# Last feed forward: the seven products of each weight set reordered, four of them accumulating in one PSUM bank

## The diff under test

The products are numbered anew and their signs changed. Before, products 0 and 4 accumulated in bank 4, 2 and 5 in bank 6, 3 and 6 in bank 7; ScalarE copied product 0, and VectorE made two intermediates and three corners with five adds. Now products 0, 2, 4 and 5 accumulate in one bank (4 in even sets, 7 in odd ones); ScalarE copies the running value after 0, 2 and 4 to the corner's place, and the end of the chain is the fourth corner. VectorE adds product 1 (bank 5), product 3 and then product 3+6 (bank 6), three adds of a set. Product 0 of the next set runs before product 5 of this one. The three first weight operands that need no sum are 0, 1 and 5. The layout of h's high and low parts is by quarters now, and a list of operands replaces the arithmetic on indices. Code for feed forwards with a layer behind them comes too (`ahead`, `half_step`, `half_sums`), and is off: only layer 3 is listed.

```diff
 # TensorE, one set
-product(o, 4, *plain(0, 0), True)
-pe.wait_ge(s7.dlo, at.dlo + 4 * s + 1)
-product(o + 1, 5, *mixed(0), True)
-...
-product(o + 2, 6, *mixed(1), True)
-...
-product(o + 3, 7, *mixed(2), True)
-pe.wait_ge(s7.first, at.first + s + 1)
-product(o + 4, 4, *plain(4, 0), False)
-pe.wait_ge(s7.post, post + 2)
-product(o + 5, 6, *mixed(3), False)
-pe.wait_ge(s7.post, post + 3)
-product(o + 6, 7, *plain(4, HT), False)
+if opening:
+    product(s, 0, corner(s), *plain(0, 0), True)
+else:
+    pe.wait_ge(s7.post, at.post + 3 * s - 2)
+if s == 0:
+    pe.wait_ge(q.act, q.at.act + 2)
+elif opening:
+    pe.wait_ge(q.upd, q.at.upd + KD * g)
+product(s, 1, 5, *plain(1, 0), True)
+pe.wait_ge(s7.copied, at.copied + 3 * s + 1)
+product(s, 2, corner(s), *mixed(0), False)
+if not opening:
+    pe.wait_ge(s7.post, at.post + 3 * s)
+product(s, 3, 6, *mixed(2), True)
+pe.wait_ge(s7.copied, at.copied + 3 * s + 2)
+product(s, 4, corner(s), *mixed(1), False)
+if more:
+    ...
+    product(s + 1, 0, corner(s + 1), *plain(0, 0), True)
+pe.wait_ge(s7.copied, at.copied + 3 * s + 3)
+product(s, 5, corner(s), *mixed(3), False)
+pe.wait_ge(s7.post, at.post + 3 * s + 2)
+product(s, 6, 6, *plain(1, 1), False)
 # ScalarE, ahead of the sets (o < 8 fills the ring)
+high(2)
+high(3)
+act.wait_ge(q.act, q.at.act + 2)
+activated(1)
+for o in range(4, RING):
+    high(o)
 # ScalarE, one set
-if not gated: (Silu of G[1], Silu of G[2:4])
-high(o + 7)
-act.wait_ge(s7.prod, at.prod + o + 1)
-nc.scalar.copy(m.p1[:, :], ps[:, 4, 0:HT]).then_inc(s7.first, 1)
-if gated and not opening:
-    pair_activated(s - 1)
-for n in range(8, 12):
-    high(o + n)
-...
+if opening:
+    corner_copied(s, 0)
+    after(0)                       # after(j) is high(place of (s, j) + 8)
+if not gated: (Silu of G[0:2])
+after(1)
+if gated and not opening:
+    pair_activated(s // 2 - 1)
+corner_copied(s, 2)
+after(2)
+after(3)
+corner_copied(s, 4)
+after(4)
+if more:
+    corner_copied(s + 1, 0)
+    after(0, s + 1)
+if gated: (Silu of G[2] from the bank, Silu of G[3])
+after(5)
+after(6)
 # VectorE, one set
 if more:
     weight_sums(s + 1)
 if gated_set and not opening:
-    act_low(2 + s - 2)
-    act_low(3 + s - 2)
-tt(m.u2[:, :], m.p1[:, :], ps[:, 5, 0:HT], ALU.subtract).then_inc(s7.post, 1)
-...
-tt(m.u3[:, :], m.u2[:, :], ps[:, 6, 0:HT], ALU.add).then_inc(s7.post, 1)
-... (sum_low 1, 2; corner c22; sum_low 3; corner c21; sum_low 6; corner c12)
+    pair_low(s // 2 - 1)
+tt(D[:, 0, :], D[:, 0, :], ps[:, 5, 0:HT], ALU.add).then_inc(s7.post, 1)
+... (odd sets: times G[0]; sum_low 2, 3)
+dve.wait_ge(s7.copied, at.copied + 3 * s + 3)
+tt(D[:, 3, :], D[:, 3, :], ps[:, 6, 0:HT], ALU.add).then_inc(s7.post, 1)
+... (odd sets: times G[3]; sum_low 4; odd sets: the bank's end times G[2]; sum_low 6)
+done(6)
+tt(D[:, 1, :], D[:, 1, :], ps[:, 6, 0:HT], ALU.add).then_inc(s7.post, 1)
+... (odd sets: times G[1])
```

More of the change, by code:

```diff
@@ L216, in rwkv_chunks, with layer_of, source @@
     return order
-LAST_LAYER = DEPTH - 1
-SEVEN_FROM = LAYER_BASE[LAST_LAYER] + C_MIX[MIXER[LAST_LAYER]]
-SEVEN_START = SEVEN_FROM + 4
+SEVEN_LAYERS = (3,)
+PLAIN = 4
+STREAM = [0]
+for _l in range(DEPTH):
+    STREAM.append(STREAM[-1] + C_MIX[MIXER[_l]] + (PLAIN if _l in SEVEN_LAYERS else C_FFN))
+def layer_of(n):
+    return sum(n >= base for base in STREAM[1:-1])
+def source(n):
+    return LAYER_BASE[layer_of(n)] - STREAM[layer_of(n)]
 GROUP_SETS = (0, 6, 14, 20)
@@ L224, with operand_order, weight_slot @@
 SETS = GROUP_SETS[GROUPS]
-PRODUCTS = 7
+RAW_PRODUCTS = (0, 1, 5)
+SUM_BANK = {2: 1, 3: 0, 4: 2, 6: 3}
+SUM_READ = {2: 4, 3: 3, 4: 2, 6: 4}
+SUM_ORDER = (2, 3, 4, 6)
 QUARTER = 4 * P
[L227 to L230, removed]
+RING = 2 * RS
 SEVEN_RAW = RAW + 1
-OPERANDS = PRODUCTS * SETS + 2 * KD * GROUPS
+def operand_order():
+    order = []
+    for g in range(GROUPS):
+        sets = range(GROUP_SETS[g], GROUP_SETS[g + 1])
+        order.append((sets[0], 0))
+        for s in sets:
+            order += [(s, 1), (s, 2), (s, 3), (s, 4)]
+            if s + 1 in sets:
+                order.append((s + 1, 0))
+            order += [(s, 5), (s, 6)]
+        order += [(("down", g, c), h) for c in range(KD) for h in range(2)]
+    return order
+OPERANDS = operand_order()
+OPERAND_AT = {_o: _n for _n, _o in enumerate(OPERANDS)}
+POOL_LOWS = []
+for _at, _j in OPERANDS:
+    POOL_LOWS.append((POOL_LOWS[-1] if POOL_LOWS else 0) + (type(_at) is tuple or _j in RAW_PRODUCTS))
 def group_of(s):
     return sum(s >= n for n in GROUP_SETS[1:])
-def set_operand(s):
-    return PRODUCTS * s + 2 * KD * group_of(s)
 def down_operand(g, c):
[L246 to L269, removed]
+    return OPERAND_AT[("down", g, c), 0]
+def weight_slot(L, o):
+    s = (2 * ((STREAM[L + 1] if L in SEVEN_LAYERS else 0) % RS) + o) % RING
     return s // 2, s % 2 * QUARTER
@@ L278, in down_chunk, with raw_chunk, seven_chunks @@
     return 2 * GROUP_SETS[g + 1] + KD * g + c
-def seven_chunks():
+def raw_chunk(o):
+    at, j = OPERANDS[o]
+    return down_chunk(*at[1:]) if type(at) is tuple else set_chunk(at) + (j == 5)
+def seven_chunks(L):
+    start = LAYER_BASE[L] + C_MIX[MIXER[L]]
     def cut(first, t, n):
@@ L286, in cut @@
             m = min(n, CH - k)
-            yield SEVEN_FROM + first + c, k, m
+            yield start + first + c, k, m
             t, n = t + m, n - m
@@ L295, in seven_chunks @@
                 c = 2 * f + s % 2 if f < first_half else 3 * first_half + 2 * (f - first_half) + s % 2
-                order.append([(SEVEN_FROM + c, 0, CH)])
+                order.append([(start + c, 0, CH)])
         for c in range(KD):
@@ L305, in seven_chunks, with seven_landed @@
     return order
-def seven_landed(r, order):
-    return 16 * sum(len(order[n]) for n in range(r % SEVEN_RAW, r + 1, SEVEN_RAW))
+SEVEN_RUNS = [len(_runs) for _runs in seven_chunks(SEVEN_LAYERS[0])]
+def seven_landed(r):
+    return 16 * sum(SEVEN_RUNS[n] for n in range(r % SEVEN_RAW, r + 1, SEVEN_RAW))
+HALVES = 48
+SET_HALVES = {_s: 2 if _s == 13 else 1 for _s in range(1, SETS)}
+DOWN_HALVES = {**{(_g, _c): 1 + _c % 2 for _g in range(GROUPS - 1) for _c in range(KD)}, (GROUPS - 1, 0): 2, (GROUPS - 1, 1): 1, (GROUPS - 1, 2): 1}
+HALVES_OF = {}
+_n = 0
+for _g in range(GROUPS):
+    for _s in range(GROUP_SETS[_g], GROUP_SETS[_g + 1]):
+        HALVES_OF[_s] = range(_n, _n + SET_HALVES.get(_s, 0))
+        _n += SET_HALVES.get(_s, 0)
+    for _c in range(KD):
+        HALVES_OF[_g, _c] = range(_n, _n + DOWN_HALVES.get((_g, _c), 0))
+        _n += DOWN_HALVES.get((_g, _c), 0)
+assert _n == HALVES
 class Weights:
@@ L457, in f_seven_h, with f_seven_ada @@
             m.h.append(g("g_h1", [P, 4, T]))
+        def f_seven_ada(m, g):
+            g("g_gap2", [P, 8 * HT])
+            m.half, m.part = [], []
+            for i in range(2):
+                m.half.append(g(f"g_half{i}", [P, 2, 512]))
+                m.part.append(g(f"g_part{i}", [P, 6 * 32]))
+                if i == 0:
+                    g("g_gap3", [P, 4 * HT - 2 * 512 - 6 * 32])
         def f_ln(t):
@@ L632, in build @@
[L632 to L636, removed]
-            n = r % SEVEN_RAW
-            return raw[:, (SEVEN_START + n) % RAW, :] if n < RAW else m_seven.raw[:, :]
+                        copied=q_rwb.first, post=q_rwb.msk, silu=q_rwb.bk, act=q_rwb.rev, prod=q_rwb.tk)
@@ new lines, in build @@
+        seven_from = Seven(gate=PAIRS, thi=PAIRS, tlo=PAIRS, tsum=PAIRS, hi=10 * PAIRS, plo=10 * PAIRS, dlo=10 * PAIRS, sum=10 * PAIRS,
+                           copied=PAIRS, post=10 * PAIRS, silu=10 * PAIRS, act=10 * PAIRS, prod=10 * PAIRS)
+        seven_at = {L: Seven(*[n + i * SEVEN_ENDS[k] for n, k in zip(seven_from, SEVEN_ENDS)]) for i, L in enumerate(SEVEN_LAYERS)}
+        LANDINGS = [(q_rwb.ld, 64 * PAIRS), (q_rwb.ldr, 16 * PAIRS), (q_rwb.ldg, 16 * PAIRS), (q_rwb.ald, 16 * PAIRS)]
+        LAST_CHUNKS = range(len(SEVEN_RUNS) - SEVEN_RAW, len(SEVEN_RUNS))
@@ new lines, in seven_land, with seven_raw, slot_freed @@
+        def seven_land(L, r):
+            queue, n = LANDINGS[r % SEVEN_RAW]
+            turns = [seven_landed(c) for c in LAST_CHUNKS if c % SEVEN_RAW == r % SEVEN_RAW]
+            return queue, n + SEVEN_LAYERS.index(L) * turns[0] + seven_landed(r)
+        def seven_raw(L, r):
+            n = r % SEVEN_RAW
+            return raw[:, (STREAM[L + 1] + n) % RAW, :] if n < RAW else m_seven.raw[:, :]
+        def slot_freed(n):
+            L = layer_of(n) - 1
+            if L not in SEVEN_LAYERS or n >= STREAM[L + 1] + RS:
+                return None
+            o = max(o for o in range(len(OPERANDS) - RING, len(OPERANDS)) if weight_slot(L, o)[0] == n % RS)
+            return q_seven.prod, seven_at[L].prod + o + 1
@@ L678, in stream @@
             def stream(first, last):
-                n = first
+                n, gap = first, source(first)
                 while n < last:
@@ L697, in pieces @@
                     for c, k0, count in runs:
```

(212 more changed lines are left out.)

290 lines of the change are left out of this document (136 added, 154 removed).

## The program it belongs to

```python
def swiglu(h, wg, wu, wd):          # h 640x1024, wg and wu 1024x2816, wd 2816x1024
    return (jax.nn.silu(h @ wg) * (h @ wu)) @ wd

fp = swiglu(modulate(yp, mp[3], mp[4]), ffn_wg[layer], ffn_wu[layer], ffn_wd[layer])
yp = layer_norm(ALPHA * yp + mp[5] * fp, ln_g[layer, 1], ln_b[layer, 1])
```

## Baseline

| what | before |
|---|---|
| median of 3 runs | 3642.81 us |
| time of the profiled execution | 3643.86 us |
| its span | 3642.1 us |
| granted TensorE clock, mean | 0.974 |
| PE busy | 3347.9 us (92%) |
| DVE busy | 2463.9 us (68%) |
| ACT busy | 1046.3 us (29%) |
| POOL busy | 1819.6 us (50%) |

### Profiler output for the unedited kernel

One profiled execution on the slowest core, in us unless ns is written; L12 is line 12 of the kernel. 1 busy time (PEld: TensorE's weight loads), 2 busy tenths in 40 slices (PEclk: granted clock), 3 DMA queues, 4 the chain that ended last, 5 costly groups with the idle time before them and its releaser, 6 DMA issues.

```text
span 3642.1 us, 72747 instructions
## 1 busy us (share of the span) xinstructions
PE 3347.9 (92%) x30644; PEld 3155.3 (87%) x30644; DVE 2463.9 (68%) x3554; ACT 1046.3 (29%) x2118; POOL 1819.6 (50%) x1441
## 2 busy tenths in 40 slices
PE   7888999999789778889999996999999999999997
PEld 5667899999789678888999995899998777899997
DVE  6666788787872567745875769885667565674556
ACT  4333231011353345542310013310013333252432
POOL 4585456565255655625565552565564222443322
PEclk9999999999899899999999997999999999999998
DMA  7111134443255444332343431344332000222221
GB/s 250 58 53 36 59 128 162 145 141 109 76 178 174 127 99 100 84 100 64 122 156 122 134 110 44 108 153 133 121 119 78 24 18 18 64 71 81 93 67 55
DMA packets 230318, 367.59 MB, mean 101 GB/s; under 512 B 105648, under 2 KB 113008, under 8 KB 229872
## 3 DMA queue, kind: packets, MB, share of 16 engines
q1 hardware_dynamic: 172752, 250.82, 22.9%
q10 hardware_dynamic: 57248, 112.18, 9.0%
HBM read 326.41 MB, written 36.54 MB: 100 GB/s over the span
## 4 chain that ended last, share of the span: by engine, by line
PE 75%; DVE 15%; ACT 3%; issue 3%; DMA 2%; SPq 1%; ACTq 0%; POOL 0%; DVEq 0%; POOLq 0%
PE ps L1184 47%; PE ps L1397 7%; PE ps L1468 4%; PE ps L1606 3%; PE ps L1253 2%; PE ps L1619 2%; PE ps L1637 2%; DVE x L2984 1%; PE ps L1578 1%; DVE m_mx L3292 1%; DVE ps L3537 1%; DVE x L2971 1%; DVE s_T L3536 1%; PE ps L1737 1%; DVE ln_cols L2944 1%
## 5 line engine op out<-in xcount | busy, mean ns | idle before, releaser
L943 POOL TENSOR_SCALAR w_hi<-w_raw 128x1024 fp32r<-128x1024 f32 x292 | 340.6, 1166 | 921.8 <-PE ps L1184 658.1
L2868 DVE SCALAR_TENSOR_TENSOR f_acc<-f_unit,silu_c,f_acc 128x512 f32<-128x512 f32 x532 | 614.4, 1195 | 8.2
L948 POOL TENSOR_TENSOR w_lo<-w_raw,w_hi 128x512 fp32r<-128x512 f32 x292 | 462.5, 1584 | 0.0
L1184 PE MATMUL ps<-f_hhi,w_hi 128*128 128x320 f32 x1968 | 448.5, 309 | 0.0
L1184 PE MATMUL ps<-f_hlo,w_hi 128*128 128x320 f32 x1968 | 448.4, 309 | 0.0
L1184 PE MATMUL ps<-f_hhi,w_lo 128*128 128x320 f32 x1968 | 448.2, 309 | 0.0
L946 POOL TENSOR_TENSOR w_lo<-w_raw,w_hi 128x512 fp32r<-128x512 f32 x292 | 425.3, 1456 | 24.4
L1184 PEld LDWEIGHTS ps<-f_hhi,w_lo 128*128 128x128 f32 x1968 | 329.2, 188 | 0.0
L1184 PEld LDWEIGHTS ps<-f_hhi,w_hi 128*128 128x128 f32 x1968 | 329.1, 188 | 0.0
L1184 PEld LDWEIGHTS ps<-f_hlo,w_hi 128*128 128x128 f32 x1968 | 328.9, 188 | 0.0
L2895 DVE SCALAR_TENSOR_TENSOR x<-ps,mod,x 128x320 f32<-128x320 f32 (+2 forms) x288 | 108.6, 433 | 282.7 <-PE ps L1184 186.4
(11 more groups left out here) (504 smaller groups left out, 8241.6 us busy)
## 6 DMA issues: line engine op xcount, KB each, us to landing
w_raw<-in_w SPq DMA_DIRECT2D x312, 512.0 KB, 3.5
f_unit<-in_ada_w ACTq DMA_DIRECT2D x76, 1024.0 KB, 5.7
up_scratch<-r_o ACTq DMA_DIRECT2D x40, 320.0 KB, 2.5
ada_ring<-in_ada_w SPq DMA_DIRECT2D x8, 1024.0 KB, 6.6
late_step<-in_ada_w SPq DMA_DIRECT2D x32, 256.0 KB, 3.5
w_raw<-in_w SPq DMA_DIRECT2D x24, 256.0 KB, 3.0
s_LW<-up_scratch SPq DMA_DIRECT2D x16, 320.0 KB, 5.5
s_LA<-up_scratch SPq DMA_DIRECT2D x8, 640.0 KB, 7.3
```

Source lines behind the costliest of these rows:

```text
L943: nc.gpsimd.tensor_scalar(whi[:, slot, :], raw[:, raw_slot, :], 1.0, 0.0, ALU.mult, ALU.add).then_inc(w_hi_done, 1)
L948: nc.gpsimd.tensor_tensor(wlo[:, slot, half:], raw[:, raw_slot, half:], whi[:, slot, half:].bitcast(F32), ALU.subtract).then_inc(w_split, 1)
L1184: last = mm(ps[:, 2 * b + h, 0:HT], w, r[:, h * HT:(h + 1) * HT], start=kt == 0 and n < 2, stop=kt == KT - 1 and n >= 4)
L2868: last = stt(acc[:, cd, :], unit[:, k, :], by, acc[:, cd, :], ALU.mult, ALU.add)
```

## On the chip

Change in run time: +0.55%.

The changed kernel takes 3665.82 us (median of five runs, 3662.0 to 3668.66), the kernel before, timed beside it, 3648.50 us. The ratio is 1.0055, with a 95% interval of 1.0037 to 1.0072: slower by 13 to 26 us. The ratio comes from all the runs; the two medians lie 17.3 us apart, which is 1.0047. The kernel before alone spreads over 3637.96 to 3650.58 us.

A forecast was written before the change was run, and what follows sets the result against it. The prediction took TensorE to bound the kernel. Even-set stalls of 7.4 us plus 2.5 us at the entry made it 9.9 us slower, giving 3652 us, range 3641 to 3664.

The forecast's parts named there:

- a change within 0.3%: Whole kernel: the changed time stays within 0.3% of the time before; chance 0.50.
- the slower kernel that came: Whole kernel: the change makes it slower by over 0.3%; chance 0.43.
- TensorE bounds the stage: In the stage's products: 820 matmuls fill 120.00 us, a product of 12 takes 1.76 us, and all matmuls are kept.
- the adds that VectorE saves buy nothing: In the stage's sets: VectorE's saved adds gain nothing by themselves; what counts is whether TensorE still never waits.
- product 4 waits about 1.05 us for the copy: Even sets opening no group: TensorE reaches product 4 at 5.3, the copy ends about 6.3; seven stalls, 7.4 us.
- So sums at 3.7: Even sets: weight sums end 3.7 us after the last set's end, from 3.2 plus about 0.5 for one more multiplication.
- The rest of the chain, from the sums to the copy: Even sets, on ScalarE: rounding to 4.4, two activation copies of 0.73 to 5.8, corner's copy of 0.42 to about 6.3.
- In odd sets the copy ends just in time: Odd sets, ahead of product 4: the copy ends near 4.9 to 5.2, with TensorE due at 5.3.
- The entry costs 2.5 us: Entry of the stage: product 1 +0.8 us, product 2 +1.9 us, with small changes +2.5 us in all, an estimate.
- product 1 was held by a later activation product: Entry: product 1 waits for the second activation product, after the low part that TensorE waited for before; +0.8 us.
- The forecast wait of 1.9 us ahead of product 2: Entry: product 2 waits for a copy behind four roundings in ScalarE's program; +1.9 us.
- It might end not slower, if the queue keeps up: Strongest opposite case: ScalarE's queue keeps up with earlier sums, and the raw second product fills part of the entry's 4.6 us stall; near 3638 us.

## Looking back

### Why the direction was right and the size was half of what came

The forecast was 3652 us, about 10 us slower, in a range of 3641 to 3664. The kernel came 20 us slower by the ratio (1.0055, interval 1.0037 to 1.0072), and its median of 3665.82 us lies beyond the range. Part of that last step is the base: the kernel before, timed beside it, took 3648.50 us, 5.7 us more than the 3642.81 that the forecast was added to. The forecast of the difference was low by half all the same. It also gave the larger chance, 0.50, to a change within 0.3%, and 0.43 to the slower kernel that came.

**The main cause of the slowdown** is the place of one ScalarE copy. Four products accumulate in one bank, and the third of them (product 4) cannot start until ScalarE has copied the running value out after product 2. In ScalarE's program the copy stood behind a rounding that needs VectorE's weight sums for the next set, and in even sets behind two activation copies. TensorE, which before stood idle only at the entry of the stage (6.0 us), lost about 1.99 us in each of the seven even sets that open no group and 0.36 us in seven odd ones, 16.4 of the stage's 21.1 us. With nothing changed but this copy put first, the kernel took 3647.04 us, 1.0010 times the kernel before (0.9999 to 1.0021), and the stage was 18.3 us shorter than in the changed kernel. With only the two activation copies put behind it (3659.89 us) the even-set wait fell from 1.99 to 0.74 us.

Point by point:

- *TensorE bounds the stage, and the adds that VectorE saves buy nothing.* Right: VectorE's busy time fell by 5.1 us (2463.9 to 2458.8), and the time rose.
- *In even sets product 4 waits about 1.05 us for the copy, seven times.* The mechanism and the count were right, the size was off: 1.99 us measured, 13.9 us in place of 7.4. The step that failed is "So sums at 3.7", 3.7 us after the set before ends. That time was read at the start of an odd set (3.2 us, every sum at 0.6 to 0.7 us) and carried over to even sets with 0.5 us for one more multiplication. Counted from the same point, the first matmul behind the set before (3242.74), the sums ended at 4.9 and the copy at 7.1 us, against 3.7 and 6.3 forecast. The rest of the chain, from the sums to the copy, took 2.3 us in place of 2.6, so 0.3 us of the error cancelled by luck. What was missing is a collision: right at the end of the set ScalarE rounds a raw weight (3242.93), this releases GpSimd's subtraction (3243.63), and VectorE's first sum (3243.87) took 1.81 us in place of 0.69. With GpSimd's subtraction held back behind the sums (3660.04 us), the sums ended at 3.8 us and the wait fell to 0.88 us, near the size that was forecast.

  In even sets this collision is not new. The trace before has it in all seven, as the start of the even set at 3389.25 shows, ScalarE first, then GpSimd, then VectorE:

```profile
3389.45 0.62 ACT L2733 CAST w_hi<-w_raw 128x512 fp32r<-128x512 f32 x1 [1.17 <-PE ps L1397]
3390.14 1.48 POOL L1154 TENSOR_TENSOR w_lo<-w_raw,w_hi 128x512 fp32r<-128x512 f32 x1 [2.21 <-ACT w_hi L2733]
3390.38 1.93 DVE L3171 TENSOR_TENSOR g_U<-g_U,g_G 128x640 f32<-128x640 f32 x1
...
3394.15 0.70 DVE L3101 TENSOR_TENSOR ps<-w_raw,ps 128x512 f32<-128x512 f32 x1
```

  There it met a 128x640 multiplication, which took 1.93 us in place of the 0.82 it took at 3284.78 with nothing beside it; in the two of the first group it met the first sum (1.81 us at 3236.24). The sums ended 5.6 us after the set's end, and nothing waited. The change takes that multiplication from ahead of the sums, and the first sum meets the subtraction. An estimate from these even-set rows, 5.6 less the 0.82 us of the multiplication alone, gives 4.8 us, against 4.9 measured. So the missing time stood in the trace before, in the even sets.
- *In odd sets the copy ends just in time.* Wrong by the same collision: 0.36 us in each of seven, 2.5 us in all, and nothing with the subtraction held back. In odd sets it is the change that makes it. Before, the rounding of the raw weight stood behind the Silu (3378.65, 1.7 us after the set before ended), and GpSimd began at 3379.33, beside the fourth sum, which was not slowed (0.70 us). In the new order the rounding runs 0.2 us after the set before ends (3230.05), and the second sum is hit:

```profile
3230.25 0.62 ACT L2824 CAST w_hi<-w_raw 128x512 fp32r<-128x512 f32 x1 [0.48 <-PE ps L1487]
3230.95 1.70 POOL L1197 TENSOR_TENSOR w_lo<-w_raw,w_hi 128x512 fp32r<-128x512 f32 x1 [1.84 <-ACT w_hi L2824]
3231.41 1.80 DVE L3235 TENSOR_TENSOR ps<-w_raw 128x512 f32<-128x512 f32 x1
```

- *Nothing was forecast for the groups' last sets.* There no product 0 of a next set lies between products 4 and 5, so product 5 follows the copy after product 4 at once: 0.78 us, three times, 2.3 us. No experiment took this term away; 0.43 us of it are the copy itself, and it stood in all four kernels with the new order.
- *The entry costs 2.5 us.* Measured about 2.2 us: from the first set's start to the first group's end 81.5 us before and 89.2 after, less 5.5 us of the waits above (2 x 1.99, 2 x 0.36, 0.78). The sum was near, the parts not. TensorE's idle time at the entry rose by only 0.9 us (4.90 and 1.14 us before; 5.38 and, ahead of product 4, 1.60 after). The forecast wait of 1.9 us ahead of product 2 did not show, since product 1 ran at a granted clock of 0.50 behind the idle time and covered it. The other 1.3 us, a term that was not forecast, is this lower clock: it lasted from 3213.3 to about 3219.2 us, 5.9 us, and slowed products 1 and 2 to 3.1 us each, where before it lasted from 3208.8 to about 3212.0, 3.2 us, and slowed one. Why it lasted longer stays open. With the copy put first the wait of 1.60 us was gone and the entry cost about 0.4 us. That product 1 was held by a later activation product was argued from the wait that the trace names (5.4 us on that product, 4.9 before), and not tried alone.
- *It might end not slower, if the queue keeps up.* It did not. The raw second product could not fill the entry's idle time, as the forecast's own reading of the code already said.

The terms measured, 13.9 + 2.5 + 2.3 + 2.2, make 20.9 us against 21.1 us for the stage. The forecast had 7.4 + 0 + 0 + 2.5.

The Trainium skill, in its page "SBUF — State Buffer", section "SBUF: two separate sides", says that VectorE and GpSimd share a pair of SBUF ports, and that a VectorE operation with two SBUF inputs and a GpSimd operation that reads SBUF exclude each other for a whole instruction. This case's traces agree: the sum with two SBUF inputs took 1.81 us behind a subtraction that had begun 0.24 us earlier and ended at 3245.12, about 0.6 us before the sum's own end at 3245.68, and 0.6 us is close to the 0.69 us of such a sum alone.

### What to carry to other kernels

When products are chained in one bank and another engine must copy the running value between them, the slack of each copy is the work that TensorE has between (here one product, 1.76 us), and whatever stands ahead of the copy in its engine's program must end within it. Put such copies ahead of anything that waits on a third engine; here moving one line gave back all but 2.8 of the 21.1 us that the stage had lost. And read the durations for a forecast from the very kind of step that it is about: the odd set that was read had sums of 0.7 us, while each of the seven even sets that it was to stand for had 1.1 us lost to GpSimd in the trace before, harmless until something waited behind it. When a change moves an instruction, follow what it releases too: in odd sets a rounding that ran 1.5 us earlier set GpSimd against VectorE.

### What the runs showed of the hardware

- VectorE's 128x512 f32 addition of two SBUF operands into PSUM took 0.69 us alone and 1.8 us when GpSimd's subtraction of the same shape had begun before it. Where the addition had begun first (3354.37, in the changed kernel) it took 0.70 us, and the subtraction behind it (3354.74) 1.49 us in place of 1.30. With one operand in PSUM it was not slowed: in the trace before, such a sum took 0.70 us at 3379.46 with GpSimd at work from 3379.33 for 1.31 us.
- After the idle 5.4 us of the entry the granted clock was 0.50, the lower of the two levels (1.2 of 2.4 GHz), from 3213.3 to about 3219.2 us, and 1.00 from 3220 on. After the idle 4.9 us before the change it was 0.50 from 3208.8 to about 3212.0. The idle gaps of 1.99 us between products left it at 1.00.
